# A decoder trunk step on eight cores: the weights of the second half multiplied without splitting, and loaded two granules to a DMA

## Chip, cores and metric

One Trainium2 chip, all 8 cores, one program on each (eight prompt blocks, eight samples). The metric is the device time of the slowest core in microseconds (us); lower is better. The kernel before takes 907.45 us, the median of 3 runs (906.85 to 908.77).

## What is computed

One layer of a hybrid decoder, for a prompt of 256 tokens and for 8 samples of 8 new tokens, all in float32. A core owns 32 prompt rows and the 8 rows of one sample, 40 rows in all:

```
h = rms_norm(x, norm_mix_pre)
u = h @ w_in                            # 2048 -> 11264: hq hf hi hgate dq dk dv g_hg g_da
o_hg = hgrn2(...);  o_da = differential attention over the past pages and the new keys
mixed = (sigmoid(g_hg) * (o_hg @ w_branch_hg) + sigmoid(g_da) * (o_da @ w_branch_da)) @ w_out
x = x + rms_norm(mixed, norm_mix_post)
gate, up = split(rms_norm(x, norm_ffn_pre) @ w_ffn_up)
x = x + rms_norm((silu(gate) * up) @ w_ffn_down, norm_ffn_post)
```

Every core needs every weight once, so each reads all the weights from HBM and uses them for few rows.

## The kernel before, in words

The weights come as a stream of **granules**, each 128 partitions by 1024 float32 (512 KB), 504 of them, in an order written out in `STREAM` (L84 to L99). 32 indirect loads of key and value pages, issued by POOL, stand in the same order (the items "k" and "v"). The sets in order: the column sets K, F, V, I woven with the row sets dq, hq, hgate, ghg0, ghg1, gda0 (176 granules together with gda1), gda1 woven with the value pages, and then, with nothing in between, the **328 granules** of hg0, hg1, da0, da1 (8 each), out0, out1 (16 each), up0 to up10 (16 each), down1 and down0 (44 each).

SP issues one DMA for each granule, in that order, into a ring of buffers `raw` (L369). The ring has 12 slots; 6 more join from item I1,7 + 13 on and 6 more from da1,1 on (`STAGES`, L109), in memory that the mixer has left. Before a DMA, `slot_free` waits until the granule that was in the slot has been split (`lo_ready`), or the page used.

**Splitting.** PE works on float32r operands in two parts: ACT copies each granule to `w_hi` in float32r (L475), and DVE subtracts, `w_lo = raw - w_hi` (L742), in four buffers each. The rows are split in the same way and packed side by side: `pack_a`, `pack_b`, `hid` have 104 columns, the high parts of the 40 rows at 0 and the low parts at 64. PE multiplies `w_hi` and `w_lo` with these (L1156; for down0, L1137, with 40 columns at a time), 512 columns per bank, so that one set fills two banks with 104 rows; ACT (`lo_rows`) moves the low rows out, and DVE (`add_rows`) adds them to the high ones. `split.upto(n)` in the ACT and DVE programs says how far the splitting goes before the next other step.

The rows of the second half are kept in two halves of 1024 columns, at partitions 0 to 39 and 64 to 103. After out1 the norm over both halves is summed with a small matmul (`paired_sums`), the rows are turned back with transposes (`turn_half`), and up0 can start. Each up set ends in `gu`, `sig`, `act_rows` and four transposes into `hid` (`turn_hidden`). After down0: squares on ACT, paired sums on PE, root on ACT (L734), reciprocal and two products on DVE (L1101, L1104), and SP stores y in four DMAs (L377).

**The start.** x comes in five parts (`X_PARTS`), each turn in front of one of the first granules. ACT makes `x_hi` (L508), DVE `x_lo` (L783), and POOL squares and adds all 16 blocks of x for the first norm (L402 to L408) before it issues the twelve constant loads. PE takes granule q of K0 only when `x_lo` has blocks 2q and 2q + 1.

Of the kernel before, what the change touches and what calls it, by code (L numbers as in the profile page):

```python
# [24 lines left out]
P = 128  # L25
# [17 lines left out]
PACK = LO_AT + ROWS  # L43
HALF = D_MODEL // 2
# [63 lines left out]
RING, WIDE, EXTRA, BUFS = 12, 6, 6, 4  # L108
STAGES = {PLACE["w", "I1", 7] + RING + 1: WIDE, PLACE["w", "da1", 1]: EXTRA}  # L109
# [28 lines left out]
def build(nc, w_stream, xT, x_pair, ck, cv, st, pt, g_pre, g_rows, hgw, lbl, lamv, table, c_ident, c_hot, c_pair,  # L138
          c_pick_s, c_pick_p, c_map, c_part, c_past, c_causal, c_rows, y, k_T, v_T, h_p, h_s):
    with ExitStack() as ctx:  # L140
# [26 lines left out]
        pack_b = sb("pack_b", [P, KT, PACK], F32R)  # L167
# [6 lines left out]
        ss_rows = sb("ss_rows", [P, 1])  # L174
# [43 lines left out]
        x_sq = sb("x_sq", [P, 4, T], F32, at_sq)  # L218
# [41 lines left out]
        raw += [sb(f"raw{j}", [P, 1024]) for j in range(RING, RING + WIDE + EXTRA)]  # L260
        hid = sb("hid", [P, FT, PACK], F32R)
# [7 lines left out]
        ss_end = sb("ss_end", [P, 2])  # L269
# [10 lines left out]
        landed = [sem(f"landed{j}") for j in range(RING + WIDE + EXTRA)]  # L280
# [7 lines left out]
        def slot_free(eng, i):  # L288

            before = PREVIOUS[i]  # L290
            if before is None:
                if SLOT[i] >= RING:
                    for name, n in MIXER_LEFT if SLOT[i] >= RING + WIDE else COLUMNS_LEFT:
                        eng.wait_ge(sem(name), n)
                return
            item = STREAM[before]
            if item[0] == "w":
                eng.wait_ge(lo_ready, NUMBER[item] + 1)
            else:
                eng.wait_ge(page_used, NUMBER[item] + 1)  # L300

        def has_landed(eng, item):
            i, n = PLACE[item], NUMBER[item]
            if item[0] == "w":
                eng.wait_ge(landed[SLOT[i]], 16 * (USE[i] + 1))
            else:
                eng.wait_ge(page_landed[n % PAGE_SEMS], 16 * (n // PAGE_SEMS + 1))
# [5 lines left out]
        MIXER_LEFT = (("o_hi", 2), ("o_lo", 2), ("states_stored", 32), ("kv_stored", 48))  # L313

        def pieces(n):

            return [slice(0, 512), slice(512, 1024)] if n == len(WEIGHTS) - 1 else [slice(0, 1024)]

        class Splitter:
# [5 lines left out]
            def upto(self, n):  # L325
                for n in range(self.n, min(n, len(WEIGHTS))):
                    self.one(n)
                    self.n = n + 1


        ROW_BANK = {"hg0": 4, "hg1": 2, "da0": 4, "da1": 2, "out0": 0, "out1": 2, "down1": 2, "down0": 0}
        ROW_BANK.update({f"up{s}": (4, 0)[s % 2] for s in range(UP_SETS)})
        ROW_X = {"hg0": (pack_b, 0), "hg1": (pack_b, 0), "da0": (pack_b, HEADS), "da1": (pack_b, HEADS),
                 "out0": (pack_a, 0), "out1": (pack_a, 0), "down1": (hid, 0)}
        ROW_X.update({f"up{s}": (pack_b, 0) for s in range(UP_SETS)})

        GAIN_BANK = (4, 4, 2)
        FREE = {"dq": [("xs_hi", 1), ("xs_lo", 1)], "hq": [("dq_out", 1)], "hgate": [("hq_out", 1)], "ghg0": [("hgate_out", 1)],
                "ghg1": [("gate_out", 1)], "gda0": [("gate_out", 2)], "gda1": [("gate_out", 3)],
                "hg0": [("gate_out", 4), ("o_hi", 1), ("o_lo", 1)], "hg1": [("states", 2)],  # L340
                "da0": [("y_out", 1), ("o_hi", 2), ("o_lo", 2)], "da1": [("y_out", 2)], "out0": [], "out1": [("y_out", 4)],
                "up0": [("gain_kept", 2)], "up1": [("mixed_root", 1)], "down1": [("gain_kept", 3)], "down0": [("up_out", UP_SETS - 1)]}
        FREE.update({f"up{s}": [("up_out", s - 1)] for s in range(2, UP_SETS)})

        HALVES = {"out0": ("m_hi", "m_lo"), "up0": ("h2_hi", "h2_lo")}
# [12 lines left out]
        def _(sp):  # L358
# [22 lines left out]
        def _(pool):  # L381
            def small_load(dst, src, name="const_landed"):
                pool.dma_start(dst, src).then_inc(sem(name), 16)

            small_load(tab[:, :], table, "first_landed")
            small_load(hot[:, :], c_hot, "first_landed")
            small_load(pair[0:PACK, :], c_pair, "first_landed")
            small_load(x_own[0:PACK, :], x_pair, "first_landed")

            links = [0]  # L390

            def chain(ins):
# [75 lines left out]
        def _(act):  # L468
            def hi(n):
# [4 lines left out]
                for cols in pieces(n):  # L474
                    act.activation(w_hi[n % BUFS][:, cols], slot[:, cols], ACT.Copy).then_inc(hi_ready, 1)  # L475
# [24 lines left out]

            act.wait_ge(sem("gain_landed"), 16)
            act.wait_ge(sem("ready"), 1)
            for q in range(8):
# [6 lines left out]
                split.upto(min(q + 1, 4))  # L510
            split.upto(5)
# [7 lines left out]
            square_sum(lo_t[0:PACK, :], x_own[0:PACK, :], ss_rows[0:PACK, :]).then_inc(sem("own_squared"), 1)  # L519
# [120 lines left out]
            copy(pack_b[:, 0:HEADS, 0:ROWS], ps[:, 6, :].rearrange("p (h t) -> p h t", h=HEADS)[:, :, 0:ROWS], "o_hi")  # L640
# [950 lines left out]
```

## Time and profile before

| | |
|---|---|
| median of 3 runs | 907.45 us |
| the profiled execution, whole | 906.8 us |
| its span on the slowest core, 7 | 905.0 us |
| spans of all cores | 900.8 to 905.0 us |
| moved by DMA on core 7 | 289.29 MB |
| busy PE, DVE, ACT | 787.9, 736.9, 607.2 us |

Busy time of PE counts the stay of each matmul in the array's pipeline, so a full row of it is not PE at its peak. The DMA share is the mean busy share of the core's 16 DMA engines; a busy DMA engine may be moving data or waiting for the memory within a packet. Windows are in us from the span's start.

### The profile page before, as it was taken

The page shows a single profiled execution, that of the slowest core. Times are in us where ns is not written, and L with a number is a line of the kernel's source. Part 1 is how long each engine was busy: PE and PEld are TensorE (multiplying, and loading weights), DVE is VectorE, ACT ScalarE, POOL GpSimd, SP SyncE. Part 2 cuts the span into 40 slices and gives each one's busy share as a digit, 9 for nine tenths or more (in the row PEclk, how much of TensorE's full clock was granted, in tenths as well). Part 3 has the DMA queues.
Part 4 walks back from the last instruction along what each step waited for, and adds up shares of the span by engine and source line. Part 5 has one row for each costly group of instructions (what it writes and reads, how often), then busy time and mean ns, then how long its engine had stood idle before and what let it go on. Part 6 is the DMA issues. An engine that isn't in the chain of part 4 may idle for free.

```text
span 905.0 us, 11610 instructions; the slowest of 8 cores (900.8 to 905.0 us)
## 1 busy us (share of the span) xinstructions
PE 787.9 (87%) x4408; PEld 543.9 (60%) x4408; DVE 736.9 (81%) x755; ACT 607.2 (67%) x672; POOL 88.9 (10%) x92
## 2 busy tenths in 40 slices
PE   5699899999999999887887988888787778877997
PEld 4688789888998887554544545554454434433443
DVE  7885976878677876569999799998898879877876
ACT  4465665556566676476687887777777667766765
POOL 6704001210020034200000000000000000000000
PEclk9899999999999999977798899898988898999999
DMA  9999999999989999999999999999999999999994
GB/s 263 280 339 283 344 293 298 323 337 328 321 262 327 342 319 318 319 356 318 343 321 346 323 341 319 346 319 346 316 349 317 345 317 344 323 337 327 338 327 171
DMA packets 80816, 289.29 MB, mean 320 GB/s; under 512 B 10097, under 2 KB 10193, under 8 KB 80758
## 3 DMA queue, kind: packets, MB, share of 16 engines
q1 hardware_dynamic: 73640, 266.77, 89.0%
q0 software_dynamic: 7120, 21.77, 8.0%
q8 instruction: 35, 0.57, 0.3%
q14 instruction: 21, 0.17, 0.1%
HBM read 285.91 MB, written 2.57 MB: 319 GB/s over the span
## 4 chain that ended last, share of the span: by engine, by line
PE 38%; DMA 31%; DVE 22%; ACT 5%; issue 2%; SPq 1%; POOL 0%; DVEq 0%; ACTq 0%; POOLq 0%
DMA raw<-w_stream 28%; PE ps L1126 17%; DVE w_lo L742 16%; PE ps L1156 14%; ACT w_hi L475 4%; DVE x_lo L783 2%; DMA x_raw<-xT 1%; SPq L369 1%; DMA raw<-cv,page_at 1%; PE ps L1172 1%; PE ps L1137 1%; DVE gu L760 1%; PE ps L1187 1%; PE ps L1227 1%; ACT junk L498 0%
## 5 line engine op out<-in xcount | busy, mean ns | idle before, releaser
L742 DVE TENSOR_TENSOR w_lo<-raw,w_hi 128x1024 fp32r<-128x1024 f32 (+1 forms) x505 | 597.0, 1222 | 143.2 <-ACT w_hi L475 138.4
L475 ACT ACTIVATE w_hi<-raw 128x1024 fp32r<-128x1024 f32 (+1 forms) x505 | 512.8, 1052 | 210.2 <-PE ps L1126 98.4
L1156 PE MATMUL ps<-w_lo,pack_b 128*104 128x512 f32 x416 | 156.1, 460 | 28.8 <-DVE w_lo L742 27.5
L1156 PE MATMUL ps<-w_hi,pack_b 128*104 128x512 f32 x416 | 151.4, 449 | 23.2 <-ACT w_hi L475 22.6
L1126 PE MATMUL ps<-x_hi,w_hi 128*128 128x264 f32 x512 | 133.2, 295 | 14.4 <-ACT w_hi L475 9.4
L1126 PE MATMUL ps<-x_lo,w_hi 128*128 128x264 f32 x512 | 129.6, 288 | 0.0
L1156 PEld LDWEIGHTS ps<-w_lo,pack_b 128*104 128x104 f32 x416 | 72.1, 193 | 91.8 <-DVE w_lo L742 72.8
L1156 PEld LDWEIGHTS ps<-w_hi,pack_b 128*104 128x104 f32 x416 | 76.8, 193 | 60.4 <-ACT w_hi L475 30.3
L1126 PEld LDWEIGHTS ps<-x_hi,w_hi 128*128 128x128 f32 x512 | 98.2, 192 | 22.6 <-ACT w_hi L475 12.8
L1126 PEld LDWEIGHTS ps<-x_lo,w_hi 128*128 128x128 f32 x512 | 98.4, 192 | 1.3
L1156 PE MATMUL ps<-w_lo,pack_a 128*104 128x512 f32 x288 | 93.9, 408 | 4.3 <-DVE w_lo L742 3.7
L1156 PE MATMUL ps<-w_hi,pack_a 128*104 128x512 f32 x288 | 94.0, 408 | 4.0 <-ACT w_hi L475 2.5
L1126 PE MATMUL ps<-x_hi,w_lo 128*128 128x264 f32 x512 | 74.3, 288 | 5.0 <-DVE w_lo L742 5.0
L1126 PEld LDWEIGHTS ps<-x_hi,w_lo 128*128 128x128 f32 x512 | 67.9, 192 | 5.4 <-DVE w_lo L742 5.4
L1156 PEld LDWEIGHTS ps<-w_lo,pack_a 128*104 128x104 f32 x288 | 47.4, 171 | 30.0 <-DVE w_lo L742 13.1
L1156 PEld LDWEIGHTS ps<-w_hi,pack_a 128*104 128x104 f32 x288 | 45.5, 172 | 17.1 <-ACT w_hi L475 3.5
L1137 PE MATMUL ps<-w_hi,hid 128*40 128x512 f32 x176 | 48.9, 399 | 3.7 <-ACT w_hi L475 3.7
L1156 PE MATMUL ps<-w_lo,hid 128*104 128x512 f32 x88 | 32.0, 446 | 11.8 <-DVE w_lo L742 9.8
L1137 PEld LDWEIGHTS ps<-w_hi,hid 128*40 128x40 f32 x176 | 20.2, 116 | 25.7 <-ACT w_hi L475 5.4
L1156 PE MATMUL ps<-w_hi,hid 128*104 128x512 f32 x88 | 28.9, 409 | 2.7 <-ACT w_hi L475 2.5
L455 POOL DMA_INDIRECT raw<-cv,page_at x16 | 22.8, 1423 | 80.4 <-DVE w_lo L742 59.8
L1156 PEld LDWEIGHTS ps<-w_lo,hid 128*104 128x104 f32 x88 | 11.8, 172 | 31.0 <-DVE w_lo L742 30.6
(276 smaller groups left out, 514.7 us busy)
## 6 DMA issues: line engine op xcount, KB each, us to landing
raw<-w_stream SPq DMA_DIRECT2D x504, 512.0 KB, 18.6
x_raw<-xT SPq DMA_DIRECT2D x3, 528.0 KB, 12.9
bias_rows<-bias_vec POOLq DMA_DIRECT2D x1, 848.0 KB, 11.6
x_raw<-xT SPq DMA_DIRECT2D x2, 264.0 KB, 5.3
s<-st POOLq DMA_DIRECT2D x1, 512.0 KB, 18.0
h_p<-s_in POOLq DMA_DIRECT2D x1, 512.0 KB, 8.5
h_s<-s POOLq DMA_DIRECT2D x1, 512.0 KB, 10.5
bias_p<-bias_rows POOLq DMA_DIRECT2D x4, 112.0 KB, 9.4
```

Source lines behind the costliest of these rows:

```text
L369: sp.dma_start(raw[SLOT[i]][:, :], w_stream[NUMBER[item]]).then_inc(landed[SLOT[i]], 16)
L455: pool.indirect_dma_start(raw[SLOT[i]][:, :], None, ck if item[0] == "k" else cv, bass.IndirectOffsetOnAxis(ap=page_at[:, item[2]:item[2] ...
L475: act.activation(w_hi[n % BUFS][:, cols], slot[:, cols], ACT.Copy).then_inc(hi_ready, 1)
L742: dve.tensor_tensor(w_lo[n % BUFS][:, cols], raw[SLOT[PLACE[WEIGHTS[n]]]][:, cols], w_hi[n % BUFS][:, cols].bitcast(F32), ALU.subtract).th ...
L760: done(dve.tensor_tensor(dst.rearrange("p (b n) -> p b n", b=2), ps[half, bank:bank + 2, :], lo_t[half, :].rearrange("p (b n) -> p b n", b ...
L783: ins = dve.scalar_tensor_tensor(x_lo[:, k, :], x_raw[:, k, :], g_cols[:, k:k + 1], x_hi[:, k, :].bitcast(F32), ALU.mult, ALU.subtract)
L1126: mm = pe.matmul(ps[:, m, 0:T], w[:, c, m, :], x[:, 2 * q + c, :], start=first, stop=last)
L1137: mm = pe.matmul(ps[0:ROWS, ROW_BANK[name] + b, :], hid[:, q, first:first + ROWS], w[:, 512 * b:512 * b + 512], start=q == 0 and w is hi_w ...
L1156: mm = pe.matmul(ps[0:PACK, bank + b, :], x[:, k0 + q, :], w[:, 512 * b:512 * b + 512], start=q == 0 and w is hi_w, stop=q == SETS[name] - ...
L1172: ins = pe.matmul(ps[32 * j:32 * j + 32, SCORE_BANKS[i // 4], i % 4 * PAGE:i % 4 * PAGE + PAGE], q_smp[:, h, :], slot[:, h * PAGE:h * PAGE ...
L1187: ins = pe.matmul(ps[32 * j:32 * j + 32, g, 0:DV], p_T[:, c, 32 * g:32 * g + 32], slot[:, h * DV:h * DV + DV], start=c == 0, stop=False)
L1227: ins = pe.transpose(ps[0:n, bank, m * P:m * P + P], stage[:, m, first:first + n], ident[:, :])
```

## The change

Three things together.

*From hg0 on nothing is split.* PE multiplies the granule as it lands, in plain float32, with 64 columns of rows (`WIDE_X`; 40 real, the rest zero), the first 512 columns of the granule into partitions 0 to 63 and the others into 64 to 127 of the same bank. The host orders the weights so that the result has the two halves where they are wanted. ACT's copies, DVE's subtractions, `lo_rows`, `add_rows` and the low parts of the rows fall away there; a slot is free when PE has used it (`used`). The four `w_hi` and four `w_lo` buffers become eight more slots from hg0 + 18 on, and 8 instead of 6 join from hg0 + 38 on, so the ring has 12, 18, 26 and then 34 slots.

*From hg0 on one DMA brings two granules.* The host lays the two side by side in each of the 128 rows (8192 B a row), the two slots are neighbours, and SP waits for both. The last two granules come singly. The 24 semaphores of the slots become 20 that the loads take in turn; a load waits for the landing of the load 20 before it.

*At the start* the squares of x move from POOL to ACT (16 activations of 128 x 264), the adding of them to DVE, and POOL's first loads wait until x has landed.

The diff, cut to its core:

```diff
-RING, WIDE, EXTRA, BUFS = 12, 6, 6, 4
-STAGES = {PLACE["w", "I1", 7] + RING + 1: WIDE, PLACE["w", "da1", 1]: EXTRA}
+RING, WIDE, BUFS, EXTRA = 12, 6, 4, 8
+PAIRS_FROM, PAIRS_TO = PLACE["w", "hg0", 0], len(STREAM) - 2
+STAGES = {PLACE["w", "I1", 7] + RING + 0: WIDE, PLACE["w", "hg0", 0] + RING + WIDE + 0: 2 * BUFS,
+          PLACE["w", "hg1", 4] + RING + WIDE + 2 * BUFS + 0: EXTRA}
+SPLIT = NUMBER["w", "hg0", 0]
+PAGE_SEMS, LANDINGS = 6, 20
+def pair_first(i):
+    return i - (i - PAIRS_FROM) % 2 if PAIRS_FROM <= i < PAIRS_TO else i
...
             item = STREAM[before]
-            if item[0] == "w":
+            if item[0] == "w" and NUMBER[item] < SPLIT:
                 eng.wait_ge(lo_ready, NUMBER[item] + 1)
+            elif item[0] == "w":
+                eng.wait_ge(used, NUMBER[item] + 1)
...
-                if item[0] == "w":
+                if item[0] == "w" and pair_first(i) == i:
+                    n, load = NUMBER[item], LOADS[item]
                     slot_free(sp, i)
-                    sp.dma_start(raw[SLOT[i]][:, :], w_stream[NUMBER[item]]).then_inc(landed[SLOT[i]], 16)
+                    if load >= LANDINGS:
+                        sp.wait_ge(landed[load % LANDINGS], 16 * (load // LANDINGS))
+                    if PAIRS_FROM <= i < PAIRS_TO:
+                        slot_free(sp, i + 1)
+                        two = bass.AP(w_stream.tensor, n * P * 1024, [[2048, P], [1, 2048]])
+                        sp.dma_start(two_slots(SLOT[i]), two).then_inc(landed[load % LANDINGS], 16)
+                    else:
+                        sp.dma_start(raw[SLOT[i]][:, :], w_stream[n]).then_inc(landed[load % LANDINGS], 16)
...
+            pool.wait_ge(sem(f"x_landed{len(X_PARTS) - 1}"), 16)
+            small_load(x_own[0:PACK, :], x_pair, "first_landed")
...
-                chain(pool.tensor_tensor(x_sq[:, :, :], chunk, chunk, ALU.mult))
...
+            def squares(q):
+                if q > 3:
+                    act.wait_ge(sem("squares_added"), q // 2 - 1)
+                for k in range(2 * q, 2 * q + 2):
+                    ins = act.activation(x_sq[q // 2 % 2][:, k % 4, :], x_raw[:, k, :], ACT.Square)
+                ins.then_inc(sem("squared"), 1)
...
+                chain(dve.tensor_tensor(sq[:, 0:2, :], sq[:, 0:2, :], sq[:, 2:4, :], ALU.add))
+                    chain(dve.tensor_tensor(sq[:, 0, :], sq[:, 0, :], sq[:, 1, :], ALU.add))
+                    done(dve.tensor_tensor(x_sum[:, :], x_sum[:, :], sq[:, 0, :], ALU.add), "squares_added")
...
-                chain(dve.tensor_tensor(lo_t[half, :].rearrange("p (b n) -> p b n", b=2), ps[half, bank:bank + 2, :],
-                                        lo_t[half, :].rearrange("p (b n) -> p b n", b=2), ALU.add))
+                dve.wait_ge(used, end_of(name))
...
             for s in range(UP_SETS):
-                add_rows(gu[:, :], 0, ROW_BANK[f"up{s}"], 14 + s, "up_out")
...
+                dve.wait_ge(used, end_of(f"up{s}"))
...
-            for b in range(2):
-                act.wait_ge(used, end_of(LAST) + b)
-                square_sum(junk2[0:ROWS, 512 * b:512 * b + 512], ps[0:ROWS, ROW_BANK[LAST] + b, :], ss_end[0:ROWS, b:b + 1]).then_inc(
+            for n, name in enumerate(("down1", "down0")):
+                act.wait_ge(used, end_of(name))
+                square_sum(junk2[0:PACK, 512 * n:512 * n + 512], ps[0:PACK, ROW_BANK[name], :], sums[0:PACK, 4 + n:5 + n]).then_inc(
                     sem("ffn_squared"), 1)
...
-                    for wait, w in ((hi_ready, hi_w), (lo_ready, lo_w)):
-                            mm = pe.matmul(ps[0:PACK, bank + b, :], x[:, k0 + q, :], w[:, 512 * b:512 * b + 512],
+                    slot = has_landed(pe, item)
+                    for b in range(2):
+                        mm = pe.matmul(ps[LO_AT * b:LO_AT * b + WIDE_X, ROW_BANK[name], :], x[:, k0 + q, :], slot[:, 512 * b:512 * b + 512],
+                                       start=q == 0, stop=q == SETS[name] - 1)
...
+    for i in range(PAIRS_FROM, PAIRS_TO, 2):
+        n = NUMBER[STREAM[i]]
+        w_stream[n:n + 2] = w_stream[n:n + 2].transpose(1, 0, 2).reshape(2, P, 1024)
```

## Rows read from the trace of the kernel before

**Rows 1.** The page: the engines' busy line, the DMA slices.

```profile
PE 787.9 (87%) x4408; PEld 543.9 (60%) x4408; DVE 736.9 (81%) x755; ACT 607.2 (67%) x672; POOL 88.9 (10%) x92
...
DMA  9999999999989999999999999999999999999994
```

**Rows 2.** Stretches, core 7: length, PE, PEld, DVE, ACT, POOL busy, clock, DMA share, GB/s.

```profile
487.00:512.00 25.00, 17.12 (x66) 10.11 (x64) 19.32 (x23) 15.77 (x21) 0.00 (x0) 0.73 0.99 324
...
600.00:650.00 50.00, 41.27 (x144) 23.95 (x142) 44.71 (x41) 36.91 (x39) 0.00 (x0) 0.90 1.00 333
```

**Rows 3.** DMA queues and issues, 600 to 700 us.

```profile
DMA packets 9146, 33.33 MB, mean 333 GB/s; under 512 B 1017, under 2 KB 1017, under 8 KB 9143
...
q1 hardware_dynamic: 9143, 33.29, 99.7%
...
raw<-w_stream SPq DMA_DIRECT2D x65, 512.0 KB, 19.1
```

**Rows 4.** Stretches of 10 us around the first granule of hg0.

```profile
360.00:370.00 10.00, 10.00 (x144) 5.93 (x146) 2.35 (x7) 5.68 (x13) 3.05 (x4) 1.00 0.83 273
...
380.00:390.00 10.00, 5.56 (x64) 3.35 (x54) 0.97 (x5) 1.96 (x7) 0.00 (x0) 0.61 1.02 343
...
430.00:440.00 10.00, 6.93 (x29) 4.75 (x28) 9.90 (x10) 6.03 (x8) 0.00 (x0) 0.84 1.00 342
```

**Rows 5.** PE in order of time: float32 matmuls, two instructions for each matmul.

```profile
444.41 1.96 PE L1443 MATMUL ps<-g_halves,to_rows 2*104 2x512 f32 x4
```

**Rows 6.** The same, for matmuls into neighbouring column groups of 32 and of 64.

```profile
109.42 1.10 PE L1258 MATMUL ps<-K_T,sg_da 128*32 128x264 f32 x16
...
359.83 0.44 PE L1364 MATMUL ps<-i_tokA,s_all 40*64 40x128 f32 x4
...
360.79 0.43 PE L1364 MATMUL ps<-i_tokA,s_all 40*64 40x128 f32 x4
```

**Rows 7.** The start in order of time: DVE's x_lo and a sum, POOL, ACT.

```profile
5.90 0.92 ACT L508 ACTIVATE x_hi<-x_raw,g_cols 128x264 fp32r<-128x264 f32 x2
6.93 0.90 DVE L783 SCALAR_TENSOR_TENSOR x_lo<-x_raw,g_cols,x_hi 128x264 fp32r<-128x264 f32 x2 [2.71 <-ACT x_hi L508]
...
9.64 2.09 POOL L402 TENSOR_TENSOR x_sq<-x_raw 128x1056 f32<-128x1056 f32 x1 [6.12 <-DMA x_raw<-xT]
...
10.48 3.01 DVE L783 SCALAR_TENSOR_TENSOR x_lo<-x_raw,g_cols,x_hi 128x264 fp32r<-128x264 f32 x2 [0.55 <-ACT x_hi L508]
...
25.89 8.01 DVE L783 SCALAR_TENSOR_TENSOR x_lo<-x_raw,g_cols,x_hi 128x264 fp32r<-128x264 f32 x8
...
37.32 1.06 ACT L475 ACTIVATE w_hi<-raw 128x1024 fp32r<-128x1024 f32 x1 [8.52 <-PE ps L1126]
...
51.06 1.26 DVE L766 TENSOR_TENSOR K_T<-ps,rs_bc 128x1056 f32<-128x1056 f32 x1
```

**Rows 8.** Stretches of 5 us at the start.

```profile
35.00:40.00 5.00, 4.91 (x18) 4.40 (x19) 4.98 (x6) 2.04 (x2) 4.28 (x8) 0.50 1.06 215
40.00:45.00 5.00, 5.00 (x34) 4.70 (x33) 2.22 (x2) 2.16 (x3) 0.00 (x0) 0.91 0.96 191
```

**Rows 9.** The end in order of time, from the last landing on.

```profile
895.17 1.16 ACT L475 ACTIVATE w_hi<-raw 128x512 fp32r<-128x512 f32 x2 [0.25 <-DMA raw<-w_stream]
...
897.89 0.59 ACT L498 ACTIVATE junk<-ps 40x512 f32<-40x512 f32 x1 [1.57 <-PE ps L1137]
...
898.38 0.19 ACT L498 ACTIVATION_READ_ACCUMULATOR junk<-ps 40x1 f32 x1
...
899.32 0.53 PE L1476 MATMUL ps<-ss_end,pair 104*104 104x1 f32 x4 [0.77 <-ACT junk L498]
...
901.15 1.73 SPq L377 DMA_DIRECT2D y<-mixed  x4
```

**Rows 10.** Packets, MB, share of the instruction queue: whole span (page), 887 to 897 us.

```profile
q14 instruction: 21, 0.17, 0.1%
...
q14 instruction: 1, 0.01, 0.3%
```

More of the change, by code:

```diff
@@ L325, in upto @@
             def upto(self, n):
-                for n in range(self.n, min(n, len(WEIGHTS))):
+                for n in range(self.n, min(n, SPLIT)):
                     self.one(n)
                     self.n = n + 1
[L331 to L334, printed above, removed]
@@ L347, in da_views, with halves_view @@
+        FREE.update({f"up{s}": [("act_out", s - 1)] for s in range(2, UP_SETS)})
+        HALVES = {"out0": "m_in", "up0": "h2_in"}
+        def halves_view(bank, n):
+            bank = ps[:, bank, :]
+            return bass.AP(bank.tensor, bank.offset, [list(bank.ap[0]), [LO_AT, 2], [PACK, n], [1, ROWS]])
         def da_views(bank):
@@ L1087, in _ @@
[L1087 to L1098 removed]
+                done(dve.tensor_tensor(act_rows[0:PACK, :], gu[0:PACK, :], bank[:, 256:512], ALU.mult), "act_out")
@@ L1414, in turn_hidden @@
                 pe.wait_ge(sem("act_out"), s + 1)
-                pe.wait_ge(sem("hid_lo"), s - 1) if s > 1 else pe.wait_ge(sem("h2_lo"), 2)
-                for k in range(4):
-                    ins = pe.transpose(ps[:, 6 + s % 2, k * ROWS:k * ROWS + ROWS], act_rows[:, k * P:k * P + P], own_ident)
-                done(ins, "hid_T")
-            def turn_half(src, half, event, first=0, end=8):
-                rows = slice(LO_AT * half, LO_AT * half + ROWS)
-                for k in range(first, end):
-                    ins = pe.transpose(ps[:, 6 + half, k * ROWS:k * ROWS + ROWS], src[rows, k * P:k * P + P], ident[rows, rows])
-                if event:
-                    done(ins, event)
@@ L1430, in paired_sums @@
+            def paired_sums(befores, first, count, bank, event):
+                for before, n in befores:
                     pe.wait_ge(sem(before), n)
-                done(pe.matmul(ps[0:PACK, bank, 0:1], pair[0:PACK, :], ss_rows[0:PACK, :], start=True, stop=True), event)
+                for n in range(count):
+                    ins = pe.matmul(ps[0:PACK, bank, 0:1], pair[0:PACK, :], sums[0:PACK, first + n:first + n + 1], start=n == 0, stop=n == count - 1)
+                done(ins, event)
@@ L1472, in _ @@
             run_through(LAST)
-            pe.wait_ge(sem("ffn_squared"), 3)
-            for b in range(2):
-                ins = pe.matmul(ps[0:PACK, 4, 0:1], pair[0:PACK, :], ss_end[0:PACK, b:b + 1], start=b == 0, stop=b == 1)
-            done(ins, "ffn_ss")
+            paired_sums([("ffn_squared", 2)], 4, 2, 2, "ffn_ss")
 def bucket(dist):
```

379 lines of the change are left out of this document (162 added, 217 removed).

## The prediction

> **What bounds the kernel now.** I read the page first, then stretches, then the DMA queues, then the two ends. On the page three engines look loaded, but the DMA slices are the fullest line, nine tenths in nearly all [rows 1]. By stretches the second half is plain: from 600 to 650 us the DMA engines are busy 1.00 of the time at 333 GB/s, and even from 487 to 512 us, where PE waits for a norm and its clock falls to 0.73, they are busy 0.99 [rows 2]. In a hundred of these us SP's queue alone fills 99.7% of the engines, and a granule needs 19.1 us from issue to landing [rows 3]. At 333 GB/s a granule of 524,288 B takes 1.57 us, so some twelve are in flight. The second half is therefore bound by the rate at which weights arrive: 328 granules by 1.57 are 516 us. The rate isn't set by what DVE and ACT do meanwhile: with DVE busy 0.97 us of ten it is 343 GB/s, with 9.90 of ten 342 [rows 4]. The first half has small holes, as the share of 0.83 between 360 and 370 us [rows 4], and a low rate at the start, 215 and 191 GB/s between 35 and 45 us [rows 8]. After the last landing, which lets ACT start at 895.17, the kernel needs 9.8 us more, to 905.0 [rows 9].
>
> **Splitting removed.** ACT loses 328 copies and DVE 328 subtractions. They lie beside the transfers, and the rate is the same with DVE idle or full [rows 4], so they are worth 0 until the last granule. PE's work stays about equal. Four float32 instructions of 512 columns in series take 1.96 us [rows 5], at most 0.49 each; a granule now needs four. In series that would be 1.96 us, more than the 1.57 of a transfer. But the two matmuls of a granule write different column groups. Sixteen instructions of 264 columns in groups of 32 took 1.10 us, where 0.49 by 264/512 by 16 is 4.0 [rows 6]: nearly four ran at once. With groups of 64, the twelve instructions of 128 columns between 359.83 and 360.79 took 0.96 us, where in series they would take 1.47 [rows 6]; they are short, so their start counts much. A granule is thus bounded by 0.98 us (two at once) and 1.28 (by the short ones' ratio), both under 1.57: cost 0. At half the clock two at once take 1.96; then PE would be busy all the time, and the ring of 34 slots (53 us of transfers) must hold until it is fast again. In the stretch with 0.73 the stall lasted under 25 us [rows 2], so I count 0. The new waits on `used` stand where DVE has nothing else queued; the up sets' chain is shorter and beside transfers.
>
> **Two granules in a DMA.** SP issues half as many instructions, but its queue is full already, so the issue is worth nothing. What is open is the rate with rows of 8192 B. The trace has none on that queue. Bounds: above, the undisturbed 343 GB/s [rows 4] against 333 [rows 3] would make 516 us into 501, a gain of 15. Below, the instruction queue moves packets of 8 KB (0.17 MB in 21); one of them took 0.3% of 16 engines by 10 us, 0.48 us (0.40 to 0.56 by the rounding) [rows 10]; two packets of 4096 B at 333 GB/s over 16 engines take 0.39. That row would cost 2 to 42% if it held for weights, though it comes from another queue. I take 0, the row of the same queue: packets of 4096 B already keep every engine busy, and a fixed cost per DMA is hidden behind eleven others.
>
> The Trainium skill, "DMA: Bandwidth & Descriptors" (Rules for kernel authors), asks for at least 1 MiB in a DMA for the highest bandwidth, and a table of its section on iDMA gives about 702 GB/s for two cores that stream together with 1 MiB loads, 351 a core; by that the 516 us would be 490 (an estimate), a gain of 26. "HBM Reference" (Specifications) speaks against a gain from size: the two cores of a domain share about 716 GB/s, 358 each. The rows are nearer to the second: 333 to 343 a core with a queue that is never empty.
>
> Waiting for two slots instead of one delays a pair by a step of the item before it. Around 360 us, where SP waits for pages and the share is 0.83, ten us lose 1.7 us of DMA [rows 4]. The delay may lose one granule's time more, 1.6 us; the eight slots that join at hg0 + 18 may return all 1.7. I take 0 between these ends. The wait for the load 20 before never binds with twelve in flight. The later join of the last eight slots holds SP until the states are stored; with 26 slots in use that is 41 us of transfers.
>
> **The start.** A pair of x_lo takes 0.90 us before POOL begins and 3.01 beside POOL's squares; there are three such pairs, and the last eight blocks take 8.01 instead of 3.6 [rows 7]. Without POOL about 11 us of DVE time come back. Against it DVE gets 4 rounds of additions, each about one sum of 128 x 1056 (1.26) [rows 7], 5.0 us: net 6 us earlier. ACT gets 16 squares of the size of x_hi, 0.46 each, 7.4 us, and had 8.5 us of waiting for PE [rows 7]: no delay. PE's K0 and the freeing of slots come earlier, and the weak stretch 35 to 45 us would fill: it lacks 10 us by (343 - 203)/343, 4.1 us [rows 4, 8]. But POOL's constant loads fall in that stretch too and are only moved. Ends 0 and 4.1; I take half, **-2.0**. The constant loads now queue behind x's landing; tab and hot aren't needed until K1, after K0's whole run, so that costs nothing.
>
> **The end.** From the last landing to the sum over the pairs are 899.32 - 895.17 = 4.15 us. Now: two rounds of float32 passes (0.98), a little start, one square of 512 columns (0.59 + 0.19, the partitions side by side) [rows 9], 2.1 in all with waits. The 5.7 us from there to the end stay, y's stores among them. **-2.0**; at half clock 1.0 less.
>
> Sum: 0 + 0 - 2.0 - 2.0 = -4.0 against the profiled execution of 906.8, so 902.8. That execution lies 0.65 under the median of 907.45; on the median's footing **903.4 us**. A run of this kernel tells about 0.2%, 1.8 us, from no change.
>
> **Rivals.**
> 1. *The rate rises.* For it: 343 GB/s is reached in stretches, and a pair halves the DMAs. Against it: full engines at 4096 B, and the same 343 whether others work or not. It gives 903.4 - 15 = 888; half of it 896. The Trainium skill's rule on 1 MiB ("DMA: Bandwidth & Descriptors", as above) is this rival's; by its 351 GB/s the time would be 877 (an estimate).
> 2. *Slower: rows of 8192 B move more slowly.* Its place is the second half's 516 us; it decides from 0.8% on (4.0 us eat the gains), and 3% gives 903.4 + 15.5 = 919. For it: the packet of 8 KB at 0.48 against 0.39 us. Against it: one record, another queue.
> 3. *PE becomes the bound*, because groups of 64 don't run side by side: 1.96 - 1.57 = 0.39 us a granule, 128 us, less some covered at the start: above 1000. For it only the weak ratio 1.5; against it the 3.7 of the groups of 32.
> 4. *It arrives nowhere*: the start's gain is lost at the holes further on, and the slowest of eight cores ends late at its DMA: 907.
>
> **How the numbers follow.** The forecast 0.46 (own range 899 to 907), rival 1 0.27, rival 2 0.10, rival 3 0.04, rival 4 0.13. Faster than 905.6: 0.42 of the forecast and 0.27 of rival 1, 0.69. Same: 0.04 and 0.10 of rival 4, 0.14. Slower: 0.10, 0.04 and 0.03 of rival 4, 0.17. The range 885 to 912 leaves out a fifth of rival 1 with a full gain beyond the undisturbed rate, most of rival 2, and rival 3, together about 0.18; the bounds of the start and the middle lie within it.
>
> **What would show it.** Right: a share of 1.00 at 331 to 336 GB/s after 400 us; two matmul starts within some ns of each other and about 1 us for a granule on PE; x_lo at 0.45 each and a rate above 300 between 35 and 45 us; under 8 us from the last landing to the end. Wrong: a rate that differs by over 1%, in either direction; PE busy without a break with SP waiting for `used`; a hole in the DMA share where the pairs begin or where the eight slots join.

## The result, and the profile of the kernel after

The kernel after takes **895.81 us** (median; 893.8 to 896.6), against 907.64 for the kernel before beside it: a ratio of 0.9863, 95% interval [0.9846, 0.9879], 11.8 us less where the forecast was 4.0 less. The profiled execution took 895.17 us, its span on core 5 893.3. Some executions of the kernels below take 3 to 5% longer, with a lower granted clock on the cores of one die (e1_single once 935 us at 0.85 there, else 904 at 0.98); medians and ratios, but for e3_half's median, leave these out.

The page of the kernel after: busy time of the engines, DMA slices, and the two kinds of weight loads with KB each and us from issue to landing.

```profile
PE 700.7 (78%) x4284; PEld 402.5 (45%) x4284; DVE 307.5 (34%) x401; ACT 258.4 (29%) x340; POOL 66.9 (7%) x77
...
DMA  9999999999989999999999999999999999999994
...
raw<-w_stream SPq DMA_DIRECT2D x163, 1024.0 KB, 33.4
raw<-w_stream SPq DMA_DIRECT2D x178, 512.0 KB, 9.7
```

DVE and ACT lost over half of their work, and the DMA line is as full as in [rows 1]. So the kernel is still bound by arriving weights, and what counts is how fast they arrive. The same window as [rows 3], DMA queues from 600 to 700 us; a packet is one contiguous piece that one of the 16 DMA engines moves:

```profile
DMA packets 4687, 34.14 MB, mean 341 GB/s; under 512 B 522, under 2 KB 522, under 8 KB 522
...
q1 hardware_dynamic: 4685, 34.11, 99.1%
...
raw<-w_stream SPq DMA_DIRECT2D x33, 1024.0 KB, 33.5
```

Half as many packets, the engines no busier, and 341 GB/s in place of 333. Over 500 to 800 us the eight cores show 331 to 332 before and 339 to 342 after. The 326 granules that come in pairs are 170.9 MB: 514.8 us at 332 GB/s and 502.7 at 340, **-12.1 us**. That alone is the whole result; what the rest did nearly cancels, as the experiments show.

The stretches that answer to [rows 2, 4], kernel after, core 5:

```profile
350.00:360.00 10.00, 10.00 (x120) 7.39 (x110) 6.01 (x6) 3.12 (x4) 4.95 (x4) 1.00 0.75 270
360.00:370.00 10.00, 9.33 (x130) 5.56 (x128) 4.98 (x10) 6.45 (x18) 2.76 (x3) 1.00 1.00 334
380.00:390.00 10.00, 2.38 (x39) 1.43 (x43) 0.00 (x0) 0.00 (x0) 0.00 (x0) 0.51 1.00 327
430.00:440.00 10.00, 10.00 (x24) 2.81 (x24) 1.38 (x2) 1.02 (x1) 0.00 (x0) 0.59 1.00 349
487.00:512.00 25.00, 22.11 (x90) 6.85 (x88) 0.90 (x2) 3.09 (x4) 0.00 (x0) 0.95 1.00 347
600.00:650.00 50.00, 32.12 (x136) 8.34 (x132) 1.81 (x4) 1.56 (x4) 0.00 (x0) 1.00 0.99 339
```

There is a hole where the pairs begin (share 0.75 in ten us, before at most down to 0.83), none later. SP's waits tell why:

```profile
SPq L418 <- PE ps L1128: 277.3, 117, 7.9
...
SPq L338 <- PE ps L1159: 44.1, 9, 13.6
```

L418 is the issue of a pair, which waits for the products of the granules that were in its slots: 277 us of waiting that cost nothing, as other loads are under way. L338 is the wait for a slot that held a value page. In the first seven pairs that is the second slot; the first one held a granule of gda1. Before the first pair SP issues nothing for 13.6 us, and there the queue runs short:

```profile
357.30 0.33 SPq L418 DMA_DIRECT2D raw<-w_stream  x1
```

PE in order of time, two pairs of granules:

```profile
700.46 1.94 PE L1128 MATMUL ps<-raw,in_b 128*64 128x512 f32 x8 [1.56 <-DMA raw<-w_stream]
703.17 1.94 PE L1128 MATMUL ps<-raw,in_b 128*64 128x512 f32 x8 [0.78 <-DMA raw<-w_stream]
```

Eight instructions in 1.94 us, two at once, 0.97 us a granule; PE then waits for the next landing.

The start, DVE in order of time [rows 7]:

```profile
10.17 0.90 DVE L812 SCALAR_TENSOR_TENSOR x_lo<-x_raw,g_cols,x_hi 128x264 fp32r<-128x264 f32 x2 [0.37 <-ACT x_hi L546]
...
21.23 1.70 DVE L812 SCALAR_TENSOR_TENSOR x_lo<-x_raw,g_cols,x_hi 128x264 fp32r<-128x264 f32 x4
...
47.28 1.25 DVE L780 TENSOR_TENSOR K_T<-ps,rs_bc 128x1056 f32<-128x1056 f32 x1
```

and the stretches there [rows 8]:

```profile
25.00:30.00 5.00, 3.02 (x13) 3.02 (x14) 4.86 (x10) 5.00 (x9) 3.19 (x6) 0.53 1.02 296
30.00:35.00 5.00, 5.00 (x31) 4.76 (x31) 5.00 (x6) 2.41 (x3) 0.00 (x0) 0.79 1.10 286
35.00:40.00 5.00, 5.00 (x38) 4.70 (x38) 3.32 (x4) 2.82 (x3) 0.00 (x0) 1.00 0.94 275
40.00:45.00 5.00, 5.00 (x37) 4.57 (x36) 2.77 (x3) 3.16 (x4) 0.00 (x0) 1.00 1.00 344
```

The engines are 3.8 us earlier (K_T at 47.28, before 51.06), but the transfers are not: the weak stretch follows POOL's constant loads (L434, 19.5 to 28 us in this execution) and has only moved from 35 to 45 us to 25 to 40.

The end in order of time [rows 9]:

```profile
885.79 0.34 PEld L1128 LDWEIGHTS ps<-raw,hid 128*64 128x64 f32 x4 [0.51 <-DMA raw<-w_stream]
887.06 0.60 ACT L526 ACTIVATE junk<-ps 104x512 f32<-104x512 f32 x1 [64.73 <-PE ps L1128]
887.55 0.19 ACT L526 ACTIVATION_READ_ACCUMULATOR junk<-ps 104x1 f32 x1
...
887.80 0.53 PE L1404 MATMUL ps<-sums,pair 104*104 104x1 f32 x4 [0.78 <-ACT junk L526]
...
889.63 1.73 SPq L428 DMA_DIRECT2D y<-mixed  x4
```

From the last landing to the sum over the pairs 2.0 us (before 4.15), to the end of the span 7.5 (before 9.8).

### The profile page after: what moved, and what is told of

Read it like the earlier page. It is cut to its first block, busy times and chain, and to the rows that moved or that the text cites. A ratio compares the mean times of both kernels' runs of the same rounds, so it can differ in the third digit from the quotient of the medians.

```text
span 893.3 us, 10472 instructions; the slowest of 8 cores (887.3 to 893.3 us)
## 1 busy us (share of the span) xinstructions
PE 700.7 (78%) x4284; PEld 402.5 (45%) x4284; DVE 307.5 (34%) x401; ACT 258.4 (29%) x340; POOL 66.9 (7%) x77
## 4 chain that ended last, share of the span: by engine, by line
DMA 60%; PE 35%; DVE 2%; ACT 1%; issue 1%; SPq 0%; POOL 0%; DVEq 0%; POOLq 0%; ACTq 0%
DMA raw<-w_stream 58%; PE ps L1113 17%; PE ps L1118 9%; PE ps L1128 3%; DMA raw<-cv,page_at 2%; DVE w_lo L756 1%; PE ps L1144 1%; PE ps L1159 1%; ACT w_hi L503 1%; PE ps L1199 1%; PE ps L1326 0%; PE ps L1419 0%; PE ps L1295 0%; DVE K_T L780 0%; PE ps L1252 0%
## 5 line engine op out<-in xcount | busy, mean ns | idle before, releaser
L1128 PE MATMUL ps<-raw,in_b 128*64 128x512 f32 x832 | 206.2, 625 | 91.3 <-DMA raw<-w_stream 89.6
L756 DVE TENSOR_TENSOR w_lo<-raw,w_hi 128x1024 fp32r<-128x1024 f32 x176 | 208.9, 1221 | 83.2 <-ACT w_hi L503 80.1
L503 ACT ACTIVATE w_hi<-raw 128x1024 fp32r<-128x1024 f32 x176 | 178.7, 1052 | 117.1 <-PE ps L1113 89.5
L1128 PEld LDWEIGHTS ps<-raw,in_b 128*64 128x64 f32 x832 | 54.8, 140 | 230.7 <-DMA raw<-w_stream 136.9
L1128 PE MATMUL ps<-raw,hid 128*64 128x512 f32 x352 | 85.0, 603 | 49.0 <-DMA raw<-w_stream 49.0
L1118 PE MATMUL ps<-w_lo,pack_a 128*104 128x512 f32 x224 | 70.8, 397 | 5.1 <-DVE w_lo L756 5.0
L1128 PEld LDWEIGHTS ps<-raw,hid 128*64 128x64 f32 x352 | 23.4, 136 | 109.9 <-issue 64.5
L1118 PE MATMUL ps<-w_hi,pack_a 128*104 128x512 f32 x224 | 71.5, 400 | 0.3 <-ACT w_hi L503 0.2
L1128 PE MATMUL ps<-raw,in_a 128*64 128x512 f32 x128 | 32.2, 636 | 10.0 <-DMA raw<-w_stream 10.0
L1118 PEld LDWEIGHTS ps<-w_hi,pack_a 128*104 128x104 f32 x224 | 33.8, 169 | 7.7 <-issue 1.9
## 6 DMA issues: line engine op xcount, KB each, us to landing
bias_rows<-bias_vec POOLq DMA_DIRECT2D x1, 848.0 KB, 11.8
```

Source lines behind the costliest of these rows:

```text
L503: act.activation(w_hi[n % BUFS][:, :], slot[:, :], ACT.Copy).then_inc(hi_ready, 1)
L756: dve.tensor_tensor(w_lo[n % BUFS][:, :], raw[SLOT[PLACE[WEIGHTS[n]]]][:, :], w_hi[n % BUFS][:, :].bitcast(F32), ALU.subtract).then_inc(lo ...
L1118: mm = pe.matmul(ps[0:PACK, 4 + b, :], pack_a[:, q, :], w[:, 512 * b:512 * b + 512], start=q == 0 and w is hi_w, stop=q == SETS[name] - 1 ...
L1128: mm = pe.matmul(ps[LO_AT * b:LO_AT * b + WIDE_X, ROW_BANK[name], :], x[:, k0 + q, :], slot[:, 512 * b:512 * b + 512], start=q == 0, stop= ...
```

## Experiments

**What gives the rate: no pairs, or pairs of short rows.** e1_single is the kernel after with one DMA for each granule:

```diff
-PAIRS_FROM, PAIRS_TO = PLACE["w", "hg0", 0], len(STREAM) - 2
+PAIRS_FROM, PAIRS_TO = PLACE["w", "hg0", 0], PLACE["w", "hg0", 0]
```

> The changed kernel, with one DMA of 512 KB and rows of 4096 B for each granule in the second half too; all else as changed. Its rate between 400 and 850 us was about 341 GB/s a core against 331 before. Theory A (the rate rises because of the pairs: larger rows or fewer, larger DMAs): the rate falls back to 330 to 334 and the time is 904 to 908 us. Theory B (it rises because ACT and DVE no longer read and write each granule in SBUF): the rate stays at 339 to 343 and the time at 894 to 898 us. A time between, at 899 to 903, would share it out.

Measured: 903.6 us, ratio 0.9966 [0.9952, 0.9980], 333 GB/s at 600 to 700 us. Without pairs the rate is the old one: the missing splitting doesn't give it.

e2_rows4k keeps the DMA of 1 MB, but the two granules lie one behind the other in HBM:

```diff
-two = bass.AP(w_stream.tensor, n * P * 1024, [[2048, P], [1, 2048]])
+two = bass.AP(w_stream.tensor, n * P * 1024, [[1024, P], [P * 1024, 2], [1, 1024]])
...
```

> The changed kernel with two granules in one DMA of 1 MB, but rows of 4096 B, twice as many packets (the host does not interleave). Theory A1 (the length of a row counts): 331 to 334 GB/s, 904 to 908 us. Theory A2 (the number or size of the DMAs counts) and theory B (the traffic of ACT and DVE): 339 to 343 GB/s, 894 to 898 us.

Measured: 906.1 us, ratio 0.9999 [0.9989, 1.0009]. Its queue from 600 to 700 us:

```profile
q1 hardware_dynamic: 8631, 33.27, 99.4%
...
raw<-w_stream SPq DMA_DIRECT2D x33, 1024.0 KB, 23.0
```

Nearly twice the packets of the kernel after, and 333 GB/s again. Over 500 to 800 us the eight cores show 332 to 333 in e1, 333 to 335 here and 339 to 342 after: the size and the number of DMAs give half a per cent at most, and the rest is the row. The Trainium skill's rule of at least 1 MiB in a DMA ("DMA: Bandwidth & Descriptors", Rules for kernel authors), which stood as rival 1's, so isn't what raised the rate here.

e3_half keeps rows of 8192 B, in two DMAs of 64 partitions:

```diff
-sp.dma_start(two_slots(SLOT[i]), two).then_inc(landed[load % LANDINGS], 16)
+for part_ in range(2):
+    two = bass.AP(w_stream.tensor, n * P * 1024 + part_ * 64 * 2048, [[2048, 64], [1, 2048]])
+    sp.dma_start(two_slots(SLOT[i])[64 * part_:64 * part_ + 64, :], two).then_inc(landed[load % LANDINGS], 16)
...
```

> The changed kernel with rows of 8192 B, but two DMAs of 512 KB (64 partitions each) for a pair, so that a DMA is as large as before. A1 (row length) and B: 339 to 343 GB/s, 894 to 898 us. A2 (number or size of the DMAs): 331 to 334 GB/s, 904 to 908 us.

Measured: 1141.7 us (1125.7 to 1152.3 in four runs, which scatter so much that no ratio is given). A miss for both theories: a new limit hides what it was to show. Its DMA queues, 600 to 700 us:

```profile
DMA packets 3418, 22.41 MB, mean 224 GB/s; under 512 B 684, under 2 KB 684, under 8 KB 684
...
raw<-w_stream SPq DMA_DIRECT2D x45, 512.0 KB, 42.7
```

e6_pitch separates the packet from the run in HBM: the two granules stay side by side in HBM, but their slots lie 32 B further apart.

```diff
+PITCH = 1032
...
-raw_near = sb("raw0", [P, RING, 1024])
+raw_near = sb("raw0", [P, RING, PITCH])
...
-two = bass.AP(w_stream.tensor, n * P * 1024, [[2048, P], [1, 2048]])
+two = bass.AP(w_stream.tensor, n * P * 1024, [[2048, P], [1024, 2], [1, 1024]])
```

> The kernel after, with the two granules of a load still one run of 8192 B in HBM, but 32 B apart in SBUF, so that a packet can be 4096 B long only. If the length of a packet sets the rate: 65,536 packets more than after on half of the stream, 333 GB/s at 600-700 us, about 905 us (ratio 0.997). If the length of the run in HBM sets it, whatever the packets: 341 GB/s, about 896 us (ratio 0.987).

Measured: 905.5 us, ratio 0.9984 [0.9969, 1.0000]; 600 to 700 us:

```profile
DMA packets 8619, 33.27 MB, mean 333 GB/s; under 512 B 506, under 2 KB 506, under 8 KB 8616
```

The two granules lie in HBM as in the kernel after, the packets are half as long, and the gain is gone. **The length of a packet sets the rate.**

**The law behind it.** e10_rows2k cuts each row of 8192 B in four:

```diff
-two = bass.AP(w_stream.tensor, n * P * 1024, [[2048, P], [1, 2048]])
+two = bass.AP(w_stream.tensor, n * P * 1024, [[512, P], [512 * P, 4], [1, 512]])
...
```

> The kernel after with each load of 1 MB made of rows of 2048 B (four to a partition, the host lays the halves of a granule one after the other), so that a packet is 2048 B long. If each packet costs about 9 ns beside its bytes (an estimate from 196, 383 and 760 ns for 4096, 8192 and 16,384 B): 102.5 ns each, 320 GB/s at 600-700 us, about 925 to 930 us (ratio 1.02). If the gain of 8192 B is a step of its own and not such a law: 333 GB/s as at 4096 B, 905 us.

Measured: 928.52 us, ratio 1.0253 [1.0227, 1.0280], as the law says.

e7_quads puts four granules side by side, from the nineteenth of hg on, and e12_eights eight, in a kernel whose first 18 granules of hg come singly:

```diff
-two = bass.AP(w_stream.tensor, n * P * 1024, [[2048, P], [1, 2048]])
-sp.dma_start(two_slots(SLOT[i]), two).then_inc(landed[load % LANDINGS], 16)
+for more in range(1, GROUP[i]):
+    slot_free(sp, i + more)
+long = 1024 * GROUP[i]
+two = bass.AP(w_stream.tensor, n * P * 1024, [[long, P], [1, long]])
+sp.dma_start(two_slots(SLOT[i], GROUP[i]), two).then_inc(landed[load % LANDINGS], 16)
...
```

> The kernel after, with four granules to a load of 2 MB, rows of 16,384 B, wherever four neighbouring slots follow one another, from the nineteenth granule of hg on. If each packet costs a fixed 9.5 ns beside its bytes (an estimate from 197.1 ns for 4096 B and 384.7 ns for 8192 B): 345 GB/s at 600-700 us and 889 us (ratio 0.980). If rows beyond 8192 B bring nothing, because packets stay at 8192 B or another limit is reached at 341 GB/s: 895 to 897 us (0.987). If the wait for four slots empties the queue: a landing's share under 0.97 and over 897 us.

Measured: 889.4 us (three runs, 889.1 to 892.0), ratio 0.9824 [0.9795, 0.9852], near the fixed cost's 889.

> The kernel with groups of four and the first 18 granules of hg one by one, and now eight granules to a load of 4 MB, rows of 32,768 B, wherever eight neighbouring slots follow (27 groups of eight, 18 of four, 10 pairs). By about 9 ns to a packet: 347 to 348 GB/s at 600-700 us where a packet is 32,768 B long, 888 to 889 us (ratio 0.981). If packets stay at 16,384 B: 890 to 892 us as with groups of four. If eight slots are freed too late for the queue: share under 0.97 and over 893 us.

Measured: 889.57 us, ratio 0.9822 [0.9805, 0.9839]. The stretch 500 to 800 us on the profiled core of e10_rows2k, e2_rows4k, the kernel after, e7_quads and e12_eights (the last two figures are the DMA share and GB/s):

```profile
500.00:800.00 300.00, 195.28 (x774) 52.13 (x770) 9.95 (x22) 12.33 (x26) 0.00 (x0) 0.96 0.98 317
```

```profile
500.00:800.00 300.00, 189.98 (x793) 50.60 (x791) 9.95 (x22) 12.36 (x26) 0.00 (x0) 1.00 1.00 333
```

```profile
500.00:800.00 300.00, 194.16 (x800) 51.54 (x796) 9.94 (x22) 10.05 (x24) 0.00 (x0) 0.99 1.00 340
```

```profile
500.00:800.00 300.00, 210.52 (x816) 62.04 (x812) 9.95 (x22) 10.95 (x25) 0.00 (x0) 0.91 1.00 345
```

```profile
500.00:800.00 300.00, 208.63 (x838) 65.15 (x836) 9.95 (x22) 12.35 (x26) 0.00 (x0) 0.87 1.00 346
```

The packet's length over a sixteenth of the rate gives the time of a packet: 103.4 ns for 2048 B, 196.8 for 4096, 385.5 for 8192, 759.8 for 16,384. Each doubling doubles the time less a constant: 2 x 103.4 - 196.8 = 10.0 ns, 2 x 196.8 - 385.5 = 8.1, 2 x 385.5 - 759.8 = 11.2. The rounding of the rates moves these by up to 2 ns, and e10's core was a little short of loads (share 0.98); at the 320 GB/s of most of its cores the first constant is 8. The packets' own records say where the constant lies. From 500 to 800 us, over all cores, 92% of the packets of 2048 B take 84 ns to within 3 (e10), 81% of those of 4096 B take 159 (before) and 66% of those of 8192 B take 309 (after): 2 x 84 - 159 = 9 ns, 2 x 159 - 309 = 9. So **about 9 ns of each packet move no bytes**, within the packet's own time, in a queue that reads 98 to 100% busy. The means of the records are longer (101, 196 and 384 ns), as the other packets take longer; why isn't shown. (e12 mixes lengths and isn't worked out.) From row to row the gain shrinks: 5.0% from 2048 to 4096 B (4.1% from 320 GB/s), 2.1% to 8192, 1.5% to 16,384. The Trainium skill names such a cost, some 3 cycles for a packet beside one for each 32 bytes ("DMA: Bandwidth & Descriptors", Why small descriptors are slow); by that 4096 to 8192 B would bring 1.2% (an estimate from that page). The runs agree in kind and show nearly twice that.

**The pairs' two slots.** e8_pairs_later takes the first 18 granules of hg singly:

```diff
-PAIRS_FROM, PAIRS_TO = PLACE["w", "hg0", 0], len(STREAM) - 2
+PAIRS_FROM, PAIRS_TO = PLACE["w", "hg0", 0] + 18, len(STREAM) - 2
```

> The kernel after, with the first 18 granules of hg one by one, so that SP waits for one slot and not for two where the value pages' slots come free. If the wait for two slots opens the hole at 350-370 us (SP's 44.1 us for line 1159's products): the share there rises from 0.75 to about 0.9 and the time falls by about 1 us, 2 us gained in the hole less 0.6 us for 9 MB at the lower rate (894 to 895 us, ratio 0.985). If the hole is there for another reason, the lower rate alone is left: 0.3 to 0.8 us slower than after (896 to 897 us).

Measured: 892.69 us, ratio 0.9848 [0.9828, 0.9868]. The time doesn't part it from the kernel after, whose interval overlaps; the trace does. The stretch 345 to 385 us of the kernel before, e1_single, e2_rows4k, the kernel after and e8_pairs_later, each on its profiled core:

```profile
345.00:385.00 40.00, 35.25 (x468) 23.81 (x460) 22.99 (x33) 20.08 (x32) 15.12 (x10) 0.97 0.94 318
```

```profile
345.00:385.00 40.00, 35.83 (x472) 24.14 (x470) 20.13 (x30) 18.26 (x31) 14.79 (x10) 1.00 1.00 330
```

```profile
345.00:385.00 40.00, 33.94 (x444) 23.05 (x440) 17.22 (x28) 15.72 (x27) 13.98 (x10) 0.92 0.96 309
```

```profile
345.00:385.00 40.00, 32.53 (x423) 22.17 (x426) 16.37 (x27) 15.71 (x27) 13.14 (x10) 0.94 0.94 314
```

```profile
345.00:385.00 40.00, 34.49 (x464) 23.45 (x464) 16.56 (x27) 15.78 (x28) 13.07 (x10) 0.95 1.00 328
```

Over the eight cores the share is 0.96 to 1.00 in e1 and e8, which have singles here, and 0.91 to 0.97 in e2 and the kernel after, which have pairs, whatever the rows; the mean rates are 328, 327, 310 and 311 GB/s. In e8 SP's wait for the value pages' slots falls from 44.1 us to

```profile
SPq L420 <- PE ps L1159: 22.7, 10, 5.4
```

and the first granule of hg goes out as soon as its own slot is free, 5.7 us before the first pair (357.30) of the kernel after:

```profile
351.63 0.33 SPq L420 DMA_DIRECT2D raw<-w_stream  x1
```

Its neighbour follows at 357.43, when the page in the second slot has been used. So the wait for two slots opens the hole beside e1: a free slot stands idle until its neighbour is free. The price is best read from e2 against e1, which have the same row length and differ in this: 0.9999 - 0.9966 = 0.33%, 3.0 us (1.4 to 4.6 by the intervals); the stretch by the cores' mean gives (328 - 310)/328 x 40 = 2.2 us. The kernel before, with singles too, has 318 GB/s there on the mean of its cores: the hole of the pairs takes the place of a smaller one, which e1 doesn't have. Whether e1 fills that by its slots or by the missing splitting isn't told apart.

**The start.** e5_start_old is the kernel after with POOL squaring x and loading its constants as before:

```diff
-pool.wait_ge(sem(f"x_landed{len(X_PARTS) - 1}"), 16)
...
+chain(pool.tensor_tensor(x_sq[:, :, :], chunk, chunk, ALU.mult))
...
-if q:
-    squares(q - 1)
```

> The kernel after, with the start of the kernel before: POOL squares x quarter by quarter into one buffer and x_lo is again made beside it, the constants are loaded in their old place. The prediction's start term: x_lo pairs at 3.01 us again, K_T product near 51 us, and 2 us slower (897.8 us, ratio to before 0.989). Rival, that the start was worth nothing because POOL's loads only moved the weak stretch of the stream from 35-45 us to 25-40 us: within 0.8 us of the kernel after (895 to 896.6 us, ratio 0.986 to 0.988).

Measured: 894.1 us (four runs, 892.9 to 898.5), ratio 0.9879 [0.9851, 0.9907]; that interval holds both. The transfers of the first 50 us speak for the rival: over the eight cores the mean rate is 288 GB/s before (274 to 301), 285 after (271 to 292) and 286 in e5 (268 to 303), with K_T at 51.95 there. In e5 the weak stretch is back at 35 to 45 us:

```profile
30.00:35.00 5.00, 0.81 (x7) 0.60 (x5) 5.00 (x7) 0.00 (x0) 4.76 (x7) 1.00 0.99 343
35.00:40.00 5.00, 4.19 (x15) 3.70 (x16) 5.00 (x6) 1.31 (x2) 4.98 (x10) 0.52 1.02 244
40.00:45.00 5.00, 5.00 (x30) 4.70 (x29) 2.04 (x3) 1.99 (x3) 0.00 (x0) 0.80 1.08 216
```

Two us of weights would be 13 GB/s more in these 50 us, and none are seen: the new start gains about nothing, as far as one profiled execution of each, with its cores 20 to 35 GB/s apart, can tell.

**Pairs beside the splitting.** e4_split_pairs is the kernel before with pairs of 8192 B, its splitting kept:

```diff
-STAGES = {PLACE["w", "I1", 7] + RING + 1: WIDE, PLACE["w", "da1", 1]: EXTRA}
+PAIRS_FROM, PAIRS_TO = PLACE["w", "hg0", 0], len(STREAM) - 2
+STAGES = {PLACE["w", "I1", 7] + RING + 0: WIDE, PLACE["w", "da1", 2]: EXTRA}
...
+two = bass.AP(w_stream.tensor, n * P * 1024, [[2048, P], [1, 2048]])
```

> The kernel before, with everything split as before, and only the pairs from hg0 on (1 MB, rows of 8192 B, neighbouring slots, a ring of 12, 18, 24 slots). Theory A: 339 to 343 GB/s and about 895 to 899 us (the end stays 2 us longer than in the changed kernel). Theory B: 331 to 334 GB/s and 906 to 910 us.

Measured: 900.89 us, ratio 0.9938 [0.9922, 0.9955]. The rate is that of pairs (338 GB/s at 600 to 700 us, DVE busy 89% of it), but there is a hole:

```profile
400.00:450.00 50.00, 37.69 (x130) 21.57 (x128) 48.56 (x49) 33.78 (x37) 2.27 (x5) 0.90 0.91 306
```

```profile
SPq L325 <- DVE w_lo L778: 49.0, 15, 6.9
```

e1 and e4 multiply to 0.9966 x 0.9938 = 0.9904; the kernel after stands at 0.9863. So the two parts together gain 0.4%, 3.7 us (some 1.2 to 6.2 by the intervals), more than the sum of each alone. The hole is as large: (338 - 306)/338 x 50 = 4.7 us on this core, the slowest. My reading was that e4 has too few slots, 18 and then 24. e11_fewer_slots puts it to the test, the kernel after with about as many:

```diff
-STAGES = {PLACE["w", "I1", 7] + RING + 0: WIDE, PLACE["w", "hg0", 0] + RING + WIDE + 0: 2 * BUFS,
-          PLACE["w", "hg1", 4] + RING + WIDE + 2 * BUFS + 0: EXTRA}
+STAGES = {PLACE["w", "I1", 7] + RING + 0: WIDE, PLACE["w", "hg1", 4] + RING + WIDE + 0: 2 * BUFS}
```

> The kernel after (nothing of the FFN split, so slots come free at their product), but with 18 slots to the nineteenth granule after the fifth of hg1, and 26 from there on, about the 18 and 24 that the pairs had beside the splitting, and not 26 and then 34. If it was the number of slots that held the pairs back beside the splitting (share 0.91 and 306 GB/s at 400-450 us): the same hole, 899 to 901 us (ratio 0.992 to 0.994). If it was the slots' late release by the splitting on VectorE: no hole there (share over 0.97), 895 to 897 us (ratio 0.987).

Measured: 893.32 us, ratio 0.9866 [0.9849, 0.9884]:

```profile
400.00:450.00 50.00, 41.28 (x177) 12.48 (x174) 7.17 (x16) 2.40 (x5) 2.76 (x5) 0.97 0.98 325
```

At 0.98 nearly no hole, and the time of the kernel after: my reading fell, the slots' number is a small part of it at most. What is left of the two theories is the splitting that frees the slots: DVE is busy 48.56 of 50 us there in e4, and a slot is free only when DVE is through with it. With singles the same splitting makes no hole (the kernel before, core 7: DVE busy 47.12 us, share 1.00, 335 GB/s), so it is the late release together with the wait for two slots. That is by exclusion; it was not tried by itself.

**The best version.** e9_quads_later joins e7 and e8, and e12 above is e9 with groups of eight.

> The kernel after with both changes that gained: the first 18 granules of hg one by one, and four granules to a load of rows of 16,384 B wherever four neighbouring slots follow, from the nineteenth on. If the two gains add (0.9824 and 0.9848 against 0.9863, -3.5 and -1.4 us): ratio 0.981, 890 to 891 us. If the quads only moved the hole and share its gain: 0.9825, 892 us. If groups of four starve at the stages' borders: over 893 us.

Measured: 890.04 us, ratio 0.9829 [0.9809, 0.9850]: the gains don't add. e7, e9 and e12 can't be told from one another; e12's interval lies under that of the kernel after, so it beats both kernels, by 1.8% and 0.4%. In e12 the rate is what the law says (347 GB/s at 600 to 700 us), but the time shows nothing of it over e9. The traces tell where it goes. From 870 to 880 us on core 1 of e9 and of e12, whose spans are 886.4 and 886.5 us:

```profile
870.00:880.00 10.00, 10.00 (x40) 2.91 (x36) 0.00 (x0) 0.00 (x0) 0.00 (x0) 0.85 0.52 193
```

```profile
870.00:880.00 10.00, 10.00 (x48) 3.09 (x44) 0.00 (x0) 0.00 (x0) 0.00 (x0) 1.00 0.41 154
```

The weights of e12 have landed earlier, and PE is still at the products of the last groups. By the packets' records the last weights land 1.7 us earlier in e12 than in e9 on the mean of the cores (874.1 and 875.8 us), and from there to the end of the span it takes 1.8 us longer (9.8 and 8.0): PE can begin with a group only when all of it has landed.

## Why the prediction was right or wrong

The sign held, and the time lies in the range 885 to 912; the size did not hold. The step that failed is the pairs' rate, taken as 0; it measured 10 to 12 us. Smaller steps missed too, and nearly cancel. The sign was luck by the forecast's own reasons: its gain was to come from the start and the end, and e2, which has all of the change but the long rows, takes the time of the kernel before (0.9999 [0.9989, 1.0009]).

- **The pairs' rate, taken as 0: wrong.** Rows of 8192 B against rows of 4096 B, all else equal (the kernel after against e2), are worth 0.9863 - 0.9999, or -12.3 us (some 2 us either way by the intervals). The prediction chose 0 because "packets of 4096 B already keep every engine busy". The reading of that row was the fault: a share of 99.7% [rows 3] says that a packet is open on every engine nearly all the time, not that bytes move all the time, and about 9 ns of each 197 do not. The upper bound of 15 us, taken from a stretch at 343 GB/s [rows 4], was near; but those ten-us stretches scatter (327 to 349 after), so that was luck and no evidence of a limit. The packet of 8 KB at 0.48 us [rows 10] pointed the other way: on the weights' queue it takes 0.385. Of the two figures that the prediction had from the Trainium skill (351 GB/s a core, "DMA: Bandwidth & Descriptors", section on iDMA; 358, "HBM Reference", Specifications) it called the rows nearer to the second; 333 to 343 lie nearer to the first.
- **Rival 1** is what came, at its half value (896): the rate rose. Its reason, fewer and larger DMAs, was not the one: e2 has them and takes the time of the kernel before.
- **Rival 2**, slower long rows, fell with the first window. **Rival 3**, PE as the bound, fell with 1.94 us for the pair. **Rival 4** fell with the result, though one half of it happened: the start's gain arrived nowhere.
- **Splitting removed, 0: about right alone, incomplete beside pairs.** e1, which has this with its slots, the start and the end, gains 0.34%, 3.1 us [1.8, 4.4]; 2.1 of it is the end by the traces, and (328 - 318)/328 x 40 = 1.2 us lie between 345 and 385 us. Beside pairs the splitting would have cost 3.7 us more, by the late release of its slots as far as e4 and e11 tell. The prediction had summed the parts as if each had its price by itself.
- **Waiting for two slots, 0 between -1.7 and +1.6: within its ends, though its parts are not 0.** The delay, priced at up to 1.6 us, costs 2.2 by the stretch and 3.0 by e2 against e1; of the return of up to 1.7, e1 shows 1.2 at most. Against the kernel before, (318 - 311)/318 x 40 = 0.9 us are lost there. It named the hole where the pairs begin as a sign of being wrong, and that came.
- **The start, -2.0: missed, measured about 0.** x_lo at 0.90 for a pair came as forecast, and the lower bound 0 with its reason, that POOL's loads only move, fits what was seen. In this kernel the engines were 3.8 us earlier, and the weights did not arrive sooner for it.
- **The end, -2.0: right**, from 4.15 to 2.0 us.

The chain of kernels before, e1, e2, after thus reads -3.1 (splitting with its slots, start and end), +3.0 (two slots), -12.3 us (rows), together the 1.37% of the ratio, 12.4 us; the medians alone give 11.8. By the rates the rows are worth 10 us from e2's 333.4 GB/s to 340.1 (the means of the cores), and 12.1 from the 332 of the kernel before.

## What to carry to other kernels

A full DMA share is not a full rate: divide a window's bytes by its packets, and if the packets are a few KB, lay the data so that more of it is contiguous on both sides. Larger groups have their price at the end, where the last one must land whole. A DMA that needs several buffers at once must not begin where these come free far apart; take singles there. Price the parts of a change together where they share a resource (here the slots), as e4 and e1 did not add.

## What was not expected of the hardware

- Packets beyond 4096 B still pay on this queue, as each packet has about 9 ns that move no bytes: 317 to 321, 331 to 335, 339 to 342 and 344 to 345 GB/s on all cores for 2048, 4096, 8192 and 16,384 B, with all eight cores streaming. The bytes must be contiguous in SBUF too: a gap of 32 B undoes it (e6).
- Transfers into 64 partitions at a time, the two halves' loads one behind the other, fill the queue (101.6% by its packets) at 224 GB/s, two thirds of the rate (e3). The Trainium skill ("SBUF — State Buffer", Door 1: The DMA port swizzle) says that partitions 0 to 63 reach eight of the 16 ports; by its 27.2 GB/s for a port that is 217.6 (an estimate from that page), and the measured 224 lies 3% above it.
- Larger groups lower PE's granted clock: a mean of 0.99, 0.91 and 0.87 over 500 to 800 us with pairs, fours and eights, between its levels of 1.2 and 2.4 GHz (0.5 and 1.0). PE waits longer between them (near 700 us up to 1.6, 2.5 and 7.6 us); that this is the reason was not tried by itself. In that stretch it costs nothing, as the rate holds.
